# Four experts fixed to the first two units of a mixture-of-experts stage

## The diff under test

Experts 4 and 5 are fixed to unit 1, as 0 and 1 are to unit 0. `WIDE` goes from 13 to 14, the wide units are 2 to 15 and not 1 to 13, and `AFTER` is (5, 8, 10). With the counts above each fixed expert fits its 64 slots, the fourteen least busy others have at most 32 tokens and the fourteen busiest at most 90 of 96, so there are 32 units and no overflow, as before.

What moves: unit 1's `raw_gu` is loaded right behind the constants, and half of its `raw_dn` ahead of `w_shd`; its other half and `gt2` are loaded behind unit 2's `raw_gu`. To make room, `w_shgu`, `mul2p` and `osq` lie elsewhere, and two small constants are loaded once more (`last`). VectorE makes the slots of both units right behind `pos`; TensorE multiplies them in two steps, row numbers first and gates later; both gathers start from the first. The tables `tabJ`, `tabK`, `start` (now in `late_tables`, unchanged) and the last five chunks of the shared expert go behind unit 0's `up`, and the next pair's `gate_slots` goes behind unit 0's `down`.

```diff
-WIDE = 13
-PINNED = (0, 1)
+WIDE = 14
+PINNED = (0, 1, 4, 5)
+FIXED = len(PINNED) // 2
...
-    wide = (unit > 0) & (unit <= WIDE)
+    wide = (unit >= FIXED) & (unit < FIXED + WIDE)
...
-        AFTER = (5, SPLIT, 9)
+        AFTER = (5, SPLIT, 10)
...
# SyncE
+            sp.wait_ge(S["misc_done"], misc_no["U1"] + 1)
             for s in range(2):
                 load(add2[:, s], mod_dram[1, s:s + 1].partition_broadcast(P), "nm_in")
...
             sp.dma_start(late[:], A["c_late"]).then_inc(S["late_in"], 16)
-            sp.dma_start(raw_dn[0][0][:], down_of(PINNED[0])).then_inc(dn_in[0], 16)
+            sp.wait_ge(S["mix_ready"], NT)
+            load_gu(1, PINNED[2:])
             for t in range(NT):
...
                 if t == 0:
-                    for s in range(2):
-                        sp.dma_start(gt2[:, s], mod_dram[3, s:s + 1].partition_broadcast(P)).then_inc(S["gt2_in"], 16)
+                    sp.dma_start(raw_dn[0][0][:], down_of(PINNED[0])).then_inc(dn_in[0], 16)
+            sp.dma_start(raw_dn[1][0][:], down_of(PINNED[2])).then_inc(dn_in[1], 16)
             sp.dma_start(w_shd[:], A["w_sh_down"][0].rearrange("(p c) n -> p c n", c=2)).then_inc(S["shd_in"], 16)
             sp.wait_ge(S["jobs_ready"], 1)
-            second = experts_of(1, (0,))
-            load_gu(1, second, (0,))
-            second += experts_of(1, (1,))
-            load_dn(1, second)
-            sp.wait_ge(S["wo_done"], wo_no["sg2"] + 1)
-            sp.wait_ge(S["begun"], 1)
-            load_gu(1, second, (1,))
             for half in range(2):
                 experts = experts_of(half + 2)
                 sp.wait_ge(S["up_done"], half + 1)
                 load_gu(half, experts)
+                if half == 0:
+                    sp.wait_ge(S["wo_done"], wo_no["sg2"] + 1)
+                    sp.dma_start(raw_dn[1][1][:], down_of(PINNED[3])).then_inc(dn_in[1], 16)
+                    for s in range(2):
+                        sp.dma_start(gt2[:, s], mod_dram[3, s:s + 1].partition_broadcast(P)).then_inc(S["gt2_in"], 16)
                 sp.wait_ge(S["y_done"], 2 * half + 4)
                 load_dn(half, experts)
# TensorE
             shared_up(1, range(6, NC))
+            def first_gates(cols_, done):
+                for u in range(FIXED):
+                    for t in range(NT):
+                        last = mm(ps[:, 1, PAIR + u * GCOL + cols_.start:PAIR + u * GCOL + cols_.stop], first_pick[u][:, t, :],
+                                  gmov[:, t, u, cols_], t == 0, t == NT - 1)
+                last.then_inc(S[done], 1)
+            pe.wait_ge(S["first_pick"], 1)
+            first_gates(slice(2 * QPU, GCOL), "first_rows")
+            shared_up(2, range(3))
             pe.wait_ge(S["ownm_ready"], 1)
...
-            pe.wait_ge(S["first_pick"], 1)
-            for t in range(NT):
-                last = mm(ps[:, 1, PAIR:PAIR + GCOL], first_pick[:, t, :], gmov[:, t, 0, :], t == 0, t == NT - 1)
-            last.then_inc(S["first_gates"], 1)
-            shared_up(2, range(3))
             shared_turn(0)
...
             for n in range(2):
                 tokens_t(0, n, True)
-            pe.wait_ge(S["hr_sb"], hr_no["sa1"] + 1)
-            up(0, 0, False)
+            pe.wait_ge(S["first_gates"], 1)
+            first_gates(slice(0, 2 * QPU), "gates_done")
+            pe.wait_ge(S["hr_sb"], hr_no["sa0"] + 1)
+            up(0, 0, False, xs_first)
+            late_tables()
+            shared_up(2, range(3, NC))
             pe.wait_ge(S["next_ready"], 1)
-            shared_turn(2)
-            turn(0, 0, False)
+            turn(0, 0, False, 2)
+            shared_turn(1)
             pe.wait_ge(S["misc_sb"], freed_all)
             pe.wait_ge(xg_in[1], 16)
             for n in range(2):
                 tokens_t(1, n)
+            shared_turn(2)
+            down(0, 0, False)
             pe.wait_ge(S["pick_ready"], 2)
-            pe.wait_ge(S["ast_ready"], 2)
             gate_slots(2)
-            down(0, 0, False)
-            up(0, 1, True)
+            up(0, 1, False)
# VectorE, right behind pos
+            for i, e in enumerate(PINNED):
+                quarters = slice(i * QPU // 2, (i + 1) * QPU // 2)
+                last_ = V.scalar_tensor_tensor(posq[:, :, quarters], posp[:, :, e:e + 1].to_broadcast([P, NT, QPU // 2]), -1.0,
+                                               off[:, :, quarters].to_broadcast([P, NT, QPU // 2]), ALU.add, ALU.subtract)
+            own(last_)
+            for u in range(FIXED):
+                last_ = V.tensor_tensor(first_pick[u][:].rearrange("p t (j s) -> p t j s", s=QTR), ..., ALU.is_equal)
+            last_.then_inc(S["first_pick"], 1)
+            weights(2, NT)
+            dve.wait_ge(S["first_rows"], 1)
+            V.tensor_scalar(slot_row[:].unsqueeze(2), o[:, :, 2 * QPU:2 * QPU + 1], -1.0, float(TOK), ALU.mult, ALU.add).then_inc(S["row_ready"], 1)
# POOL
             pool.wait_ge(S["h2_out"], 16 * NT)
-            pool.wait_ge(S["first_row"], 1)
-            G.indirect_dma_start(xg[:, 0], ...)
-            pool.sem_inc(S["begun"], 1)
-            pool.wait_ge(S["row_ready"], 1)
-            G.indirect_dma_start(xg[:, 1], ...)
+            gather(0)
             with pool.Fori(0, SPLIT) as p:
                 pool.wait_ge(S["xt_done"], 4 * p + 4)
                 gather(p + 1)
```

More of the change, by code:

```diff
@@ L77, in shape_constants @@
     unit, quarter = np.arange(NMAIN)[:, None], np.arange(QPU)[None, :]
-    wide = (unit > 0) & (unit <= WIDE)
+    wide = (unit >= FIXED) & (unit < FIXED + WIDE)
     first = quarter < np.where(wide, 3, 2)
-    ranks = np.where(first, unit - 1, FREE - unit)
-    ranks[0] = np.where(first[0], FREE, FREE + 1)
+    ranks = np.where(first, unit - FIXED, FREE + FIXED - 1 - unit)
+    for u in range(FIXED):
+        ranks[u] = np.where(first[u], FREE + 2 * u, FREE + 2 * u + 1)
     rankof = np.broadcast_to(ranks.reshape(1, -1), (P, QMAIN))
@@ L287, in build @@
         place = at("place", 193, [P, 2, TOK], F32R)
-        first_pick = at("first_pick", 193, [P, NT, P], F32R)
+        first_pick = [at(f"first_pick{k}", (193, 172)[k], [P, NT, P], F32R) for k in range(FIXED)]
+        xs_first = at("xs_first", 118, [P, NC, P])
+        last = at("last", 4.875, [P, 2 * NE])
+        earlier, b_router = last[:, 0:NG * NG], last[:, NE:2 * NE]
         act_a = at("act_a", 172, [P, DE])
@@ L939, in gate_slots @@
             def gate_slots(first, bank=3):
-                for k in range(first == 0, 2) if isinstance(first, int) else range(2):
+                for k in range(2):
                     for t in range(NT):
@@ L1033, in up, with turn @@
                     for a, b, j in columns(wide):
-                        last = mm(ps[a:b, 0, :], xs[:, c, half * P + a:half * P + b], raw_gu[half][j][:, c, :], c == 0, c == NC - 1)
+                        last = mm(ps[a:b, 0, :], x[:, c, a:b], raw_gu[half][j][:, c, :], c == 0, c == NC - 1)
                 last.then_inc(S["up_done"], 1)
-            def turn(p, half, more):
+            def turn(p, half, more, bank=3):
                 u = 2 * p + half
@@ L1829, in _ @@
             V.tensor_scalar(ownm[0:NE], lc("rankof")[0:NE], rank[0:NE], None, ALU.is_equal).then_inc(S["ownm_ready"], 1)
-            weights(2, NT)
+            dve.wait_ge(S["weight_ready"], NT)
+            high_, low_ = (gmov[:, :, 0:FIXED, q * QPU:(q + 1) * QPU] for q in range(2))
+            for i, e in enumerate(PINNED):
+                h = slice(i % 2 * QPU // 2, (i % 2 + 1) * QPU // 2)
+                last_ = V.tensor_copy(high_[:, :, i // 2, h], weight[:, :, e:e + 1].to_broadcast([P, NT, QPU // 2]))
+            own(last_)
+            for i, e in enumerate(PINNED):
+                h = slice(i % 2 * QPU // 2, (i % 2 + 1) * QPU // 2)
+                last_ = V.tensor_tensor(low_[:, :, i // 2, h], weight[:, :, e:e + 1].to_broadcast([P, NT, QPU // 2]),
+                                        high_.bitcast(F32)[:, :, i // 2, h], ALU.subtract)
+            last_.then_inc(S["first_gates"], 1)
+            shared_act(0)
             i = take("tabR")
@@ new lines, in gated @@
+            def gated(p, half):
+                u = 2 * p + half
+                dve.wait_ge(S["silu_done"], u + 1)
+                dve.wait_ge(S["turned"], u + 1)
+                V.scalar_tensor_tensor(act_a[:], ps[:, 0, DE:2 * DE], gslot[:, half:half + 1], sil[:], ALU.mult, ALU.mult)\
+                    .then_inc(S["gated"], 1)
+            dve.sem_inc(S["gated"], 1)
+            dve.sem_inc(S["pick_ready"], 1)
+            dve.wait_ge(S["xt_done"], 2)
+            V.tensor_copy(xs_first[:, 4:8, :], ps[:, 2, :].rearrange("p (c s) -> p c s", c=4)).then_inc(S["xs_dve"], 1)
@@ new lines, in _ @@
+            dve.sem_inc(S["yl_done"], 2)
+            dve.sem_inc(S["acc_done"], 6)
+            i = take("tabJ")
+            freed(V.scalar_tensor_tensor(posq[:, :, FIXED * QPU:QMAIN], i[:, 0:NT * QMAIN].rearrange("p (t j) -> p t j", t=NT)[:, :, FIXED * QPU:], -1.0,
```

(5 more changed lines are left out.)

177 lines of the change are left out of this document (71 added, 106 removed).

## What the kernel has to compute

```python
scores = sigmoid(t @ w_router)                    # (384, 64)
sel = scores + b_router
# the 4 best of 8 groups (sum of a group's two best), then the 8 best experts within them
w = scores[top_e]; w = w / sum(w) * 2.5
a = silu(einsum('td,edf->tef', t, w_exp_gate)) * einsum('td,edf->tef', t, w_exp_up)   # 64 experts, f = 256
routed = einsum('tef,efd->td', a * gates[:, :, None], w_exp_down)
shared = (silu(t @ w_sh_gate) * (t @ w_sh_up)) @ w_sh_down
out = x + gt2 * (routed + shared)
```

## Baseline

| what | before |
|---|---|
| median of three runs | 770.78 us |
| the profiled execution | 770.25 us |
| its span, first to last instruction | 768.1 us |
| granted TensorE clock, mean share of full speed | 0.998 |
| TensorE matmul (PE) busy | 741.4 us, 97% |
| VectorE (DVE) busy | 389.8 us, 51% |
| ScalarE (ACT) busy | 133.1 us, 17% |
| POOL busy | 51.6 us, 7% |
| moved by DMA | 268.79 MB, 350 GB/s over the span |
| share of the chain that ended last | PE 87%, DVE 5%, DMA 4%, issue 2%, ACT 1% |

### Profiler output for the unedited kernel

The page is one execution under the profiler, slowest core; times in us unless marked ns, Lnnn a source line. Parts: engine busy times, 40 slices in busy tenths (PEclk is TensorE's granted clock), DMA queues, the critical chain, the costliest instruction groups (busy, mean ns, idle before and its releaser), DMA issues.

```text
span 768.1 us, 13548 instructions
## 1 busy us (share of the span) xinstructions
PE 741.4 (97%) x5035; PEld 350.3 (46%) x5035; DVE 389.8 (51%) x876; ACT 133.1 (17%) x284; POOL 51.6 (7%) x52
## 2 busy tenths in 40 slices
PE   4999999889999899999999999999999999999998
PEld 1454434475555444435435344443544445434433
DVE  2236358584776535435545345443554435434557
ACT  3124001310111111211111111121111111211120
POOL 0000001100000111011010110101101001011000
PEclk9999999999999999999999999999999999999999
DMA  9994466660728889999999999999999999999992
GB/s 337 386 391 155 166 224 252 248 208 1 282 85 337 358 347 426 425 422 423 425 425 428 414 423 425 422 427 422 422 421 425 427 420 423 427 425 425 422 392 82
DMA packets 40943, 268.79 MB, mean 350 GB/s; under 512 B 5292, under 2 KB 7980, under 8 KB 21968
## 3 DMA queue, kind: packets, MB, share of 16 engines
q1 hardware_dynamic: 36304, 255.77, 81.7%
q0 software_dynamic: 4608, 12.59, 4.2%
HBM read 269.01 MB, written 3.52 MB: 355 GB/s over the span
## 4 chain that ended last, share of the span: by engine, by line
PE 87%; DVE 5%; DMA 4%; issue 2%; ACT 1%; SPq 0%; POOL 0%; POOLq 0%; DVEq 0%; ACTq 0%
PE ps L558 80%; PE ps L1017 4%; DMA xg<-h_spill,slot_row 3%; DMA ada<-in_w_ada 1%; PE ps L1044 1%; PE ps L868 0%; DVE probT L1635 0%; PE ps L635 0%; DVE x L1709 0%; DVE xtmp L1707 0%; DVE h L1733 0%; DVE keyT L1580 0%; DVE h L1734 0%; ACT sq L1295 0%; SPq L423 0%
## 5 line engine op out<-in xcount | busy, mean ns | idle before, releaser
L558 PE MATMUL ps<-raw_gu,xs 128*32 128x512 f32 x2048 | 225.9, 593 | 0.3 <-ACT xs L1361 0.3
L558 PEld LDWEIGHTS ps<-raw_gu,xs 128*32 128x32 f32 x2048 | 65.4, 110 | 144.6 <-issue 144.0
L558 PE MATMUL ps<-raw_dn,ast 128*32 128x512 f32 x1024 | 116.5, 595 | 0.0
L1939 DVE SCALAR_TENSOR_TENSOR act_a<-ps,small,sil 128x256 f32<-128x256 f32 x32 | 15.5, 483 | 179.8 <-ACT sil L1343 179.8
L1963 DVE TENSOR_TENSOR acc<-acc,ps 128x512 f32<-128x512 f32 x174 | 106.2, 678 | 0.0
L558 PE MATMUL ps<-ys,place 128*128 128x512 f32 x360 | 98.6, 410 | 0.0
L558 PEld LDWEIGHTS ps<-ys,place 128*128 128x128 f32 x360 | 63.3, 189 | 36.0 <-issue 25.2
L1956 DVE TENSOR_TENSOR ys<-ps,ys 128x512 fp32r<-128x512 f32 x60 | 41.5, 692 | 62.8 <-ACT ys L1356 62.8
L2118 POOL DMA_INDIRECT xg<-h_spill,slot_row x30 | 34.2, 1139 | 408.7 <-DVE slot_row L1893 404.1
L558 PEld LDWEIGHTS ps<-raw_dn,ast 128*32 128x32 f32 x1024 | 30.0, 109 | 65.0 <-issue 63.2
L1356 ACT CAST ys<-ps 128x512 fp32r<-128x512 f32 x60 | 35.1, 585 | 104.0 <-PE ps L558 104.0
(11 more groups left out here) (317 smaller groups left out, 643.9 us busy)
## 6 DMA issues: line engine op xcount, KB each, us to landing
raw_gu<-in_c_gate_up SPq DMA_DIRECT2D x64, 2048.0 KB, 14.3
raw_dn<-in_w_exp_down SPq DMA_DIRECT2D x64, 1024.0 KB, 13.8
ada<-in_w_ada SPq DMA_DIRECT2D x16, 512.0 KB, 11.3
ada2a<-in_w_ada SPq DMA_DIRECT2D x8, 1024.0 KB, 4.8
ada2b<-in_w_ada SPq DMA_DIRECT2D x8, 1024.0 KB, 6.3
w_out<-in_w_out SPq DMA_DIRECT2D x1, 4096.0 KB, 12.9
w_qk<-in_w_in SPq DMA_DIRECT2D x2, 1024.0 KB, 14.4
w_v<-in_w_in SPq DMA_DIRECT2D x1, 2048.0 KB, 13.5
```

What stands on the lines that cost most here:

```text
L558: return nc.tensor.matmul(out, l, r, start=first, stop=last)
L1939: V.scalar_tensor_tensor(act_a[:], ps[:, 0, DE:2 * DE], gslot[:, half:half + 1], sil[:], ALU.mult, ALU.mult)\
```

## Timing with the edit

About level: a run takes 0.45% more time than it did.

The changed kernel takes 774.70 us, the median of five runs (772.48 to 776.03), against 770.78 us before. The ratio is 1.0045, 95% interval 1.0027 to 1.0064: slower by 0.45%, just inside the 0.5% that counts as no change. Run once more beside other experiments it gave 773.06 us and 1.0033 (1.0016 to 1.0050). The forecast was 772.0 us, range 768.0 to 775.5. The profiled execution of the change, 772.48 us, is the fastest of the five, so its trace has to explain 2.1 us and not the 3.9 between the medians.

The account below looks back on a forecast made before the run. PE's own work bounds the kernel from the second pair on, so only the stretch before it counts. PE's order (-0.9) and the longer late wait net +1.7: span 769.8 plus 2.15 gives 771.9, forecast 772.0 us, range 768.0 to 775.5.

Parts of the forecast that it names:

- rival (b): PE's clock drops in the longer wait ahead of unit 1's `down`, costing 1.7 us: 773.6 us; chance 16%.
- The three waits of PE that should go: Ahead of the second pair, waits for `first_pick` (-0.7), `xs` (-0.3) and unit 0's gated product (-0.6 us) vanish.
- Small matmuls: Row numbers and gates of both first units take six matmuls each, where six were enough before: +0.8 us.
- First gather: Unit 0's gather meets little load, takes 4.0 us, lands at 256.0; PE waits about 1.1 us: no gain.
- Rival (c): Unit 0's gather takes its old 9.64 us though the queue is empty: 5.7 us later, 777.6 us; chance 12%.
- PE's order: PE's reordered work up to the next pair's transposes puts it 0.9 us ahead.
- The late gather: Next pair's second gather, issued 2.5 us later, takes 12.0 us beside loads; PE waits 3.4 us; +1.7 in all.
- rival (a): The next pair's gather takes 8.4 us or less and is hidden: -1.8 us, 768.4 us; chance 22%.
- The clock: Behind the late gather's wait, the main forecast counted no clock drop; only rival (b) did, at 1.7 us.
- The weights: In the pairs, `raw_gu` lands 20.5 us after issue, needed at 23.2; lag no worse, so no PE wait.
- the lucky end of rival (a): The next pair's gather is hidden and unit 0's first gather is in time too: 767.2 us.
- (d): The fixed experts don't fit; one overflow tile adds a pair, 30.3 us: 802; chance 5% with things unseen.

Follow-up runs that it names:

- e4: The changed kernel with unit 1's `raw_gu` loaded right behind `w_shd` again, not fetched early; 783.70 us, ratio 1.0175.
- e6: The changed kernel with `gt2` loaded later, behind the weights of units 2 and 3; 768.54 us, ratio 0.9980.
- e5: e1 with two more shared chunks of tile 2 drawn ahead of PE's wait for unit 0's gather; 768.73 us, ratio 0.9980.
- e1: The changed kernel with `gate_slots(2)` moved back ahead of unit 0's `down`; 769.44 us, ratio 0.9983.
- e2: The changed kernel with the next pair's row-number product and unit 1's transposes ahead of the last shared chunk; 769.28 us, ratio 0.9986.
- e3b: The changed kernel with three added matmuls (2.6 us) in PE's wait for the next pair's second gather; 771.44 us, ratio 1.0018.
- e10: The changed kernel run again with nothing edited; 773.06 us, ratio 1.0033.
- e3: The changed kernel with six added matmuls (5.2 us) in PE's wait for the next pair's second gather; 774.34 us, ratio 1.0053.

## Review

### Why the prediction was right, and where not

The time lay in the range, and the mechanism was the one forecast: PE comes out ahead, and then waits longer for a gather issued later. The forecast itself was 2.7 and 1.1 us under the two medians. The sum is that of the traced execution, 0.53 us under the median, so that against the median it stands for 772.4 and not 772.0. And 774.70 is in the range only because its upper end took in rival (b): what came is the forecast's wait with (b)'s clock. Step by step:

- *The three waits of PE that should go* (`first_pick`, `xs`, `act_a`) are gone.
- *Small matmuls*, +0.8: 0.99 us (249.10 to 250.09) and 0.74 (256.38 to 257.12), where six took 0.81 before; +0.92.
- *First gather*, 4.0 us and a PE wait of 1.1: 3.86 and 1.36. The choice of the low end, on the ground that the queue is empty, was right, and e4 shows the ground: 10.3 us with load beside it. Rival (c) falls with that. The Trainium skill ("DMA: Bandwidth & Descriptors", section on the anatomy of one DMA on the gpsimd path) gives a fixed 2.0 us plus bytes at 436 GB/s; by an estimate from that page it is 3.2 us. The unloaded rows, 3.86 and 4.2 us, lie 0.7 to 1.0 us above it, the loaded ones, 8.0 to 13.2 us, far above it. The spill of 3.0 us, which the prediction set beside that figure, was issued by SyncE and not by POOL.
- *PE's order*, 0.9 us ahead at the next pair's transposes: 1.37 once the trunk's 0.39 is taken off.
- *The late gather*, 12.0 us and a wait of 3.4: 11.75 and 3.21, and 13.2 and 4.72 in another execution. I had the two causes in the sum (issue 2.5 us later, `gt2` among the load), but weighed only the first as something that could be put right. e6 says that the second alone is worth the whole wait. Without that load came what rival (a) describes: a second gather of 8.0 us (at most 8.4 was the condition), no wait, and 768.54 us for the 768.4 of (a).
- *The clock* is the step that failed. The sum left it at nothing, and rival (b) had 16% at 1.7 us. It came: half clock behind the wait in both traces of the change, at 1.53 us in the first and 2.56 in the second. With it my sum of 771.9 becomes 773.4, and (b) itself named 773.6; the medians are 774.70 and 773.06. I had a row in which less idle time, 1.6 us of 4, was followed by it, and no row of a long wait without it, so (b) deserved more than a third of the forecast's chance. It is no certainty: e4's late wait of 3.29 us went without it. The Trainium skill ("TensorE: Matmul & The Clock Gate", section on HAM oscillation) describes such a case, a wait for DMA behind which matmuls start at the lower clock; the 0.50 at 290.80 us agrees.
- *The weights*: no wait for `raw_gu`, no more lag than before, right (17.6 us against 20.5). But the limit of 23.2 us was too wide. It counts from the end of an `up`, while the second load is issued some 0.7 us behind that (718.60 and 719.28 in e5), which leaves 22.7 us at 395 us (395.57 - 0.71 - 372.16), and the load took 23.37. Near the end of the run the room is smaller: there PE would have begun at 741.08 (741.64 - 0.56), 21.8 us behind the issue, and the load took 22.3. Before the change the queue had about 2 us left (22.7 - 20.5), not 2.7, so the lucky end of rival (a), 767.2 us, could hardly have come true: e5 took away both waits and got 768.73.
- *(d)*, overflow: none; the rest of 472.5 us is that of before.

### What to carry to other kernels

Where the work between two long loops is put in a new order, follow each small product that starts a transfer. PE was 1.4 us ahead here and lost it because a matmul of 0.8 us had gone behind a `down` of 3.6, and a load that nobody needed yet lay beside the transfer it started. Price a wait of several us on TensorE at the wait and the half-clock work behind it. And where the loop behind is near the limit of the DMA queue, reckon how far its landings are from being late before counting a gain ahead of it: PE's time there is bought from the queue's slack. Before two traces are set against each other, look whether they agree ahead of the stage in question: here one held 1.7 us of half clock in the trunk that the other did not.

### What was not expected of the hardware

- A wait of about 1.3 us also brought the clock down, in some executions: behind waits of 1.28 to 1.78 us unit 0's `up` took 8.77 us in the traces of e1, e2 and e3b, and behind waits of 1.23 to 1.40 us it took 7.07 in those of the change, of e10, e3 and e6. What decides it, these runs don't show, nor why the trunk lost clock at 148 us in six of thirteen traces.
- 1 MB of `gt2` made the loads issued behind it land some 4 us later, where its bytes at 427 GB/s would take 2.5.
- The gathers run on POOL's own queue, and still the load on SyncE's queue sets their length: 3.7 to 4.7 us with next to nothing beside the first pair's, 8.0 to 13.2 for the late ones beside weights.
